# Halves of x made in the stage before, in two alternating homes, and the K/V stage without its barrier

### What does this kernel compute?

```python
def swiglu(xn, w_in, w_out):
    a, b = jnp.split(xn @ w_in, 2, axis=-1)
    return (jax.nn.silu(a) * b) @ w_out

# trunk, DEPTH = 2, D_MODEL = 1024, D_FF = 2816, all float32
for layer in range(2):
    if layer == 1:                     # shared keys and values
        kv = rmsnorm(x, kv_norm) @ kv_w        # 1536 columns; key parts normed and rotated
        ctx = build_context(...)       # compress: blocks of 32 rows of the cache, 16 apart,
                                       # times w1, gelu, times w2; the keys normed and rotated
    x = x + 0.5 * swiglu(rmsnorm(x, ffn_norm[layer, 0]), w_in, w_out)
    if layer == 0:
        mix = retention(rmsnorm(x, ret_norm), ...)   # 4 heads, 6144 columns in, 1024 out
    else:
        mix = nsa_mixer(rmsnorm(x, nsa_norm), ...)   # compressed, selected, window attention
    x = x + mix
    x = x + 0.5 * swiglu(rmsnorm(x, ffn_norm[layer, 1]), w_in, w_out)
```

### Which lines change?

The halves of x get two homes: a (with retention's buffers) and b (with the K/V buffers); `X_SPLIT` says which stage reads which. From the second stage on, a stage's halves are made during the output tiles of the stage before: ScalarE's `high` follows the tile's square, VectorE's `low` follows one tile later, in retention it is packed in the last four tiles, and for ffn2 one tile goes with each compression item. The last square and last low half stay in `norm_dve`. In kv the second page buffer now lies on `kraw` and the prompt's rearranged rows on two resting tiles; the barrier becomes waits on single semaphores, the eight copies of the prompt move up between two weight splits, and batch 1 of the pages is asked for before three of the four stores. The last keys' sums, spread and rotation move into ffn2's first pair of blocks.

```diff
-            xh_r, xl_r = sb(s, "xh_r", [P, KT, NT], F32R), sb(s, "xl_r", [P, KT, NT], F32R)
+            xh_a, xl_a = sb(s, "xh_a", [P, KT, NT], F32R), sb(s, "xl_a", [P, KT, NT], F32R)
...
+            xh_b, xl_b = sb(kvp, "xh_b", [P, KT, NT], F32R), sb(kvp, "xl_b", [P, KT, NT], F32R)
...
-                xh_f, xl_f = sb(s, "xh_f", [P, KT, NT], F32R), sb(s, "xl_f", [P, KT, NT], F32R)
...
+                pg0 = sb(s, "cmp_pages_0", [P, NPG, 512])
                 kraw = sb(s, "kv_raw", [P, 8, NT])
...
-                pg0 = sb(s, "cmp_pages_0", [P, NPG, 512])
...
-                with ExitStack() as s2:
-                    xh_k = sb(s2, "xh_k", [P, KT, NT], F32R)
-                    xl_k = sb(s2, "xl_k", [P, KT, NT], F32R)
-                pages_in = [pg0, sb(s, "cmp_pages_1", [P, NPG, 512])]
-                xp = sb(s, "cmp_prompt", [P, 2, G, 8, 32])
...
-                    xh_n = sb(s2, "xh_n", [P, KT, NT], F32R)
-                    xl_n = sb(s2, "xl_n", [P, KT, NT], F32R)
...
-                ah, al = sb(s, "ah", [P, KT, NT], F32R), sb(s, "al", [P, KT, NT], F32R)
...
+        xh_r, xl_r, xh_k, xl_k, xh_n, xl_n, ah, al = xh_a, xl_a, xh_b, xl_b, xh_b, xl_b, xh_b, xl_b
+        X_SPLIT = ((xh_b, xl_b), (xh_a, xl_a), (xh_a, xl_a), (xh_b, xl_b), (xh_b, xl_b), (xh_b, xl_b), (xh_a, xl_a))
+        X_GAIN = (G_FFN, G_RET, G_FFN + 8, G_KV, G_FFN + 16, G_NSA, G_FFN + 24)
+        pages_in = [pg0, kraw.rearrange("p a c -> p (a c)")[:, 0:NPG * 512].rearrange("p (j c) -> p j c", j=NPG)]
+        xp = [t.rearrange("p a c -> p (a c)")[:, 0:G * 8 * 32].rearrange("p (g t c) -> p g t c", g=G, t=8)
+              for t in (sq, xf)]
...
-        def high(act, xh, g0, k):
-            act.activation(xh[:, k, :], x[:, k, :], ACT.Copy, scale=gain[:, g0 + k:g0 + k + 1]).then_inc(xh_ready, 1)
-
-        def norm_act(act, n, m, xh, g0):
+        def high(act, m, k):
+
+            act.activation(X_SPLIT[m][0][:, k, :], x[:, k, :], ACT.Copy,
+                           scale=gain[:, X_GAIN[m] + k:X_GAIN[m] + k + 1]).then_inc(xh_ready, 1)
...
+        def low(dve, m, k):
+
+            xh, xl = X_SPLIT[m]
+            dve.wait_ge(xh_ready, 8 * m + k + 1)
+            dve.scalar_tensor_tensor(xl[:, k, :], x[:, k, :], gain[:, X_GAIN[m] + k:X_GAIN[m] + k + 1],
+                                     xh[:, k, :].bitcast(F32), ALU.mult, ALU.subtract).then_inc(xn_ready, 1)
...
-            else:
-                s = STAGES[m]
-                act.wait_ge(w_used, U0[s])
-                if m == KEPT:
-                    act.wait_ge(free[0], F0[s])
-                    act.wait_ge(free[1], F1[s])
-                    act.wait_ge(hq_out, I_Q)
-                high(act, xh, g0, 0)
-                if m in SQUARED:
-                    act.wait_ge(free[1], F1[s])
-                    square(act, m, KT - 1, 1, sq[:, 1, :])
-                    high(act, xh, g0, 1)
-                    split_high(act, U0[s] + 1, 1, UA)
-                for k in range(2 if m in SQUARED else 1, KT):
-                    high(act, xh, g0, k)
...
-            for k in range(KT):
-                low(k)
-                if m == 0 and k == 1:
-                    split_low(dve, 1, 1, UA)
-                if m == 0 and k:
-                    add_square(dve, m, k, k % 2)
-                if m in SQUARED and k == 0:
-                    add_square(dve, m, KT - 1, 1)
-                if m in SQUARED and k == 1:
-                    split_low(dve, U0[STAGES[m]] + 1, 1, UA)
...
+            if m == 0:
+                for k in range(KT):
+                    low(dve, m, k)
+                    if k == 1:
+                        split_low(dve, 1, 1, UA)
+                    if k:
+                        add_square(dve, m, k, k % 2)
+            elif m != KEPT:
+                add_square(dve, m, KT - 1, 1)
+                low(dve, m, KT - 1)
...
-        def first_pair_pe(pe, u, uses, hi, lo, m):
+        def first_pair_pe(pe, u, uses, hi, lo, m, before_second=None, between=None):
...
+                    if before_second:
+                        before_second()
                     take_block(pe, u + 1, 1, uses[1])
                 if m != KEPT and k == (KT - 1 if m == 0 else 4):
                     mean_pe(pe, m)
+                if between:
+                    between(k)
                 if k >= LAG:
                     j = k - LAG
...
+            xh, xl = X_SPLIT[m]
+            late = (last_keys_taken, last_keys_pe) if s == "ffn2" else (None, None)
...
-                    first_pair_pe(pe, ub, (f0, f1), xh_f, xl_f, m)
+                    first_pair_pe(pe, ub, (f0, f1), xh, xl, m,
+                                  before_second=late[0] and (lambda: late[0](pe)),
+                                  between=late[1] and (lambda k: late[1](pe, k)))
...
+            norm_act(act, n, m)
             stored(act, f)
-            norm_act(act, n, m, xh_f, G_FFN + 8 * f)
...
-                def outs(i, more=True):
-                    if more:
-                        split_high(act, ub + 24 + 2 * i, 0, UB if more == 2 else UA)
-                    end = h and m + 1 in SQUARED
-                    last_i = isinstance(i, int) and i == KT // 2 - 1
-                    if end:
-                        for k in range(1 if last_i else 2):
-                            act.wait_ge(free[k], (F0, F1)[k][s] + 15 * h + FH + i + 1)
-                            first = isinstance(i, int) and i == k == 0
-                            square(act, m + 1, 2 * i + k, k, r[:, :] if first else sq[:, k, :])
-                    if more and not (end and last_i):
-                        split_high(act, ub + 25 + 2 * i, 1, UB if more == 2 else UA)
+                def outs(i):
+                    split_high(act, ub + 24 + 2 * i, 0, UB)
+                    split_high(act, ub + 25 + 2 * i, 1, UB)
+
+                def outs_ahead(i, size):
+                    for k in range(2):
+                        split_high(act, ub + 24 + 2 * i + k, k, size)
+                        act.wait_ge(free[k], (F0, F1)[k][s] + 15 * h + FH + i + 1)
+                        square(act, m + 1, 2 * i + k, k, sq[:, k, :] if i or k else r[:, :])
+                        high(act, m + 1, 2 * i + k)
...
+                if h and not last:
+                    for i in range(KT // 2):
+                        outs_ahead(i, UB if i < KT // 2 - 1 else UA)
...
-                def outs(i, more):
+                def out(i, k):
+                    dve.wait_ge(w_used, ub + 23 + 2 * i + k)
+                    t = wide_d(x[:, ds(2 * i + k, 1), :])
+                    dve.scalar_tensor_tensor(t, bank2(2 * k), 0.5, t, ALU.mult, ALU.add).then_inc(free[k], 1)
...
+                def outs_ahead(i, more):
                     for k in range(2):
-                        if more == 2 and k == 0:
+                        j = 2 * i + k
+                        if more and k == 0:
                             split_low(dve, ub + 24 + 2 * i, 0, UB)
-                        if h and m + 1 in SQUARED and not (isinstance(i, int) and 2 * i + k < 2):
-                            add_square(dve, m + 1, 2 * i + k - 1, 1 - k)
-                        dve.wait_ge(w_used, ub + 23 + 2 * i + k)
-                        t = wide_d(x[:, ds(2 * i + k, 1), :])
-                        dve.scalar_tensor_tensor(t, bank2(2 * k), 0.5, t, ALU.mult, ALU.add
-                                                 ).then_inc(free[k], 1)
-                        if more == 2 and k == 1:
+                        if j > 1:
+                            add_square(dve, m + 1, j - 1, 1 - k)
+                        if j:
+                            low(dve, m + 1, j - 1)
+                        out(i, k)
+                        if more and k:
                             split_low(dve, ub + 25 + 2 * i, 1, UB)
-                        if more == 1 and not (k and h and m + 1 in SQUARED):
-                            split_low(dve, ub + 24 + 2 * i + k, k, UA)
+                        if not more:
+                            split_low(dve, ub + 30 + k, k, UA)
...
+                if h and not last:
+                    for i in range(KT // 2):
+                        outs_ahead(i, i < KT // 2 - 1)
...
             for i in range(4):
-                if more or i < 3:
-                    split_high(act, u0 + 12 + 2 * more + i, i % 2, UA)
-                for k in range(0 if more else 2 - i // 3):
+                if more:
+                    split_high(act, u0 + 14 + i, i % 2, UA)
+                for k in range(0 if more else 2):
+                    if k:
+                        split_high(act, u0 + 12 + i, i % 2, UA)
                     act.wait_ge(free[k], (a0, a1)[k] + (5, 4)[k] + i)
                     square(act, 2, 2 * i + k, k, sq[:, k, :] if i or k else r[:, :])
+                    high(act, 2, 2 * i + k)
...
+                    if not more and i > 1:
+                        for j in ((0, 1), (2, 3), (4,), (5, 6))[2 * i + k - 4]:
```

(152 more changed lines are left out.)

9 lines of the change are left out of this document (3 added, 6 removed).

### What did one profiled run look like?

The page is one execution under the profiler, slowest core; times in us unless marked ns, Lnnn a source line. Parts: engine busy times, 40 slices in busy tenths (PEclk is TensorE's granted clock), DMA queues, the critical chain, the costliest instruction groups (busy, mean ns, idle before and its releaser), DMA issues.

```text
span 3021.9 us, 52444 instructions
## 1 busy us (share of the span) xinstructions
PE 2855.9 (95%) x21215; PEld 2636.8 (87%) x21215; DVE 1372.5 (45%) x1999; ACT 761.1 (25%) x1164; POOL 205.5 (7%) x298
## 2 busy tenths in 40 slices
PE   7999999999999899999999999999978867999999
PEld 7999998787877699999988899999955546999999
DVE  4434433535354644344432442444568843543342
ACT  3211222222222222122313221222235522321121
POOL 0000003212121000000002000000010031000000
PEclk9999999999999899999999999999979989999999
DMA  3222222334242323222326122232140064222222
GB/s 113 81 86 77 91 90 91 119 119 146 93 166 70 119 79 95 71 83 95 110 65 240 56 86 81 77 94 76 56 154 1 2 201 135 70 83 87 75 86 89
DMA packets 83119, 287.58 MB, mean 95 GB/s; under 512 B 10464, under 2 KB 18720, under 8 KB 82352
## 3 DMA queue, kind: packets, MB, share of 16 engines
q1 hardware_dynamic: 64224, 212.37, 22.3%
q0 software_dynamic: 18768, 73.42, 7.1%
HBM read 260.97 MB, written 33.16 MB: 97 GB/s over the span
## 4 chain that ended last, share of the span: by engine, by line
PE 85%; DVE 6%; issue 2%; DMA 2%; ACT 2%; POOL 1%; POOLq 1%; ACTq 0%; DVEq 0%
PE ps L426 71%; PE ps L643 4%; DVE att_stats L1730 1%; PE ps L1264 1%; PE ps L1240 1%; DVE probs L1742 1%; PE ps L694 1%; PE ps L1632 1%; DVE probs_T L1752 1%; DMA out_state_s<-sample_state 1%; DMA sample_state<-in_state 1%; ACT w_high L304 1%; PE ps L1117 1%; DMA cmp_pages<-in_pages_cmp 1%; PE ps L686 1%
## 5 line engine op out<-in xcount | busy, mean ns | idle before, releaser
L309 DVE TENSOR_TENSOR w_low<-w_staged,w_high 128x1024 fp32r<-128x1024 f32 (+1 forms) x334 | 443.4, 1328 | 540.1 <-ACT w_high L304 530.2
L304 ACT ACTIVATE w_high<-w_staged 128x1024 fp32r<-128x1024 f32 (+1 forms) x334 | 372.3, 1115 | 1068.6 <-PE ps L426 941.0
L426 PE MATMUL ps<-xh_f,w_high 128*128 128x288 f32 x2816 | 612.0, 298 | 29.1 <-DVE xl_f L404 20.6
L426 PE MATMUL ps<-xl_f,w_high 128*128 128x288 f32 x2816 | 609.3, 297 | 0.0
L426 PE MATMUL ps<-xh_f,w_low 128*128 128x288 f32 x2816 | 609.0, 297 | 0.0
L426 PEld LDWEIGHTS ps<-xh_f,w_high 128*128 128x128 f32 x2816 | 457.2, 190 | 33.1 <-issue 24.2
L426 PEld LDWEIGHTS ps<-xl_f,w_high 128*128 128x128 f32 x2816 | 456.9, 190 | 0.0
L426 PEld LDWEIGHTS ps<-xh_f,w_low 128*128 128x128 f32 x2816 | 456.5, 190 | 0.0
L426 PE MATMUL ps<-hl,w_high 128*128 128x288 f32 x1408 | 302.7, 296 | 0.0
L426 PE MATMUL ps<-hh,w_low 128*128 128x288 f32 x1408 | 302.6, 296 | 0.0
L426 PE MATMUL ps<-hh,w_high 128*128 128x288 f32 x1408 | 302.6, 296 | 0.0
(11 more groups left out here) (371 smaller groups left out, 3620.4 us busy)
## 6 DMA issues: line engine op xcount, KB each, us to landing
w_staged<-in_wa SPq DMA_DIRECT2D x270, 512.0 KB, 3.6
w_staged<-in_wb SPq DMA_DIRECT2D x64, 704.0 KB, 4.0
sample_state<-in_state POOLq DMA_DIRECT2D x32, 512.0 KB, 7.1
out_state_s<-sample_state POOLq DMA_DIRECT2D x32, 512.0 KB, 4.3
cmp_pages<-in_pages_cmp POOLq DMA_DIRECT2D x36, 256.0 KB, 4.7
cmp_pages<-in_pages_cmp SPq DMA_DIRECT2D x28, 256.0 KB, 4.6
k_pages<-in_pages_k SPq DMA_DIRECT2D x32, 128.0 KB, 3.5
v_pages<-in_pages_v POOLq DMA_DIRECT2D x32, 128.0 KB, 3.8
```

What stands on the lines that cost most here:

```text
L304: act.activation(wh[:, slot, 0:size], wf[:, slot, 0:size], ACT.Copy).then_inc(hi_ready, 1)
L309: dve.tensor_tensor(wl[:, slot, 0:size], wf[:, slot, 0:size], wh[:, slot, 0:size].bitcast(F32), ALU.subtract).then_inc(lo_ready, 1)
L426: mm = pe.matmul(ps[:, out + h, 0:HALF], w[:, slot, cols:cols + P], m[:, h * HALF:(h + 1) * HALF], start=(first and n == 0), stop=(last an ...
```

### How long did it take before?

| what | value |
|---|---|
| time, median of 3 runs (lowest, highest) | 3025.99 us (3011.61, 3028.83) |
| span of the profiled execution | 3021.9 us |
| TensorE (PE) busy | 2855.9 us, 95% of the span |
| weight load (PEld) busy | 2636.8 us, 87% |
| VectorE (DVE) busy | 1372.5 us, 45% |
| ScalarE (ACT) busy | 761.1 us, 25% |
| GpSimd (POOL) busy | 205.5 us, 7% |
| TensorE waiting for low halves of x at line 404, ffn stages | 20.6 us, 8 times, longest 12.2 (the program's start) |
| DMA | 287.58 MB, mean 95 GB/s |
| share of the ending chain on PE line 426 (all hi/lo products) | 71% |

### Did it help?

Faster: a run takes 1.2% less time than it did.

The changed kernel takes 2985.75 us (median of 4 runs, 2984.81 to 2987.05), against 3023.51 us for the kernel before on the same chip: ratio 0.9882, 95% interval 0.9855 to 0.9909. The profiled execution spans 2985.4 us against 3021.9.

The account below looks back on a forecast made before the run. TensorE works 95% of the time, so the kernel moves only where it idles or is clocked lower: seven places, about 47 us. Returns sum to about 39 us (1.3%), giving 2987 us, range 2971 to 3001.

Parts of the forecast that it names:

- Stage changes: At ret, kv, nsa and ffn3: TensorE passes over with no gap and stays at 2.4 GHz, returning 3.0, 3.8, 5.2, 6.4 us.
- the lower clock of the stage starts: At the seven places: clock loss, length times one less the granted clock, counted with idle; together about 47 us.
- ffn1, forecast 4.3 us: Change from retention to ffn1: VectorE's added work exceeds a tile of about 3.2 us, so 4.3 of 7.2 us return.
- half a microsecond: After the first pair in feed-forward stages: mean, root and reciprocal end near the pair's end, leaving about half a microsecond's wait.
- K/V stage, forecast 5 us: Before the compression: barrier goes, second page batch comes earlier, prompt's copies fit VectorE's waits; 5 of 6.9 us return.
- that rhythm: In the compression: the later batches of pages keep their rhythm, so 5 of 6.9 us return.
- the last keys inside ffn2's first pair: At ffn2's start: the last keys' products move inside the first pair of blocks, returning 11 of 14 us.
- The stronger fear: Unpaused TensorE granted 1.2 GHz longer, or stalled by crowded VectorE tails: 78 us cost, about 3065 us; chance of slower 0.03.

### Why was the prediction right?

The kernel was forecast at 2987 us and takes 2985.75, 37.8 us less than before. The main cause is the one named: the halves of x are made during the stage before, so TensorE passes from one stage to the next without a pause, or with a shorter one. With the halves of five stages made at the stage start again, and all else left as changed, the kernel took 3009.2 us, so this part alone is worth 23.4 of the 37.8 us. The gains below are read from the traces before and after, each as the lead that the same matmul gained from one place to the next.

- **Stage changes, forecast 3.0, 3.8, 5.2 and 6.4 us at ret, kv, nsa and ffn3.** Measured: 3.8, 4.0, 5.8 and 6.2. At the first three TensorE went over without idle time and with its clock at 1.00; at ffn3 0.8 us of waiting stayed. With the halves put back at the stage starts these four cost 3.8, 3.8, 5.9 and 5.7 us.
- **Lower clock belongs to the pause.** The forecast counted the lower clock of the stage starts as part of what comes back. Making TensorE wait at each stage's start for all eight tiles of halves, with no other work added, cost 31.0 us, of which 21.6 were pauses and the rest the clock: behind a pause of 3.95 us at ffn3 a matmul of 128x288 started every 0.24 us (1.2 GHz) and not every 0.13 (2.4 GHz). The Trainium skill, "TensorE: Matmul & The Clock Gate", section "HAM oscillation — how this bites in real kernels", tells of waits that bring TensorE back to its lower clock each time; the trace agrees for the five pauses of 3.95 to 5.8 us (0.86 to 0.93 behind them), while behind pauses of up to 1.8 us the clock fell at ffn1, nsa and ffn3 (0.91, 0.87 and 0.84) and stayed at 1.00 at kv.
- **ffn1, forecast 4.3 us because VectorE's work in retention's last tiles exceeds a tile.** Measured 4.1. In the changed kernel TensorE waits there 3.3 us in two pieces: 1.15 for the second block's low half, which VectorE makes late, as forecast, and 2.1 after the first pair, where the forecast had half a microsecond. The change had put ScalarE's wait for the stores behind the root, and its table load came to stand behind the gate product; with that wait ahead of the root again, 2.1 became 0.8.
- **K/V stage, forecast 5 us.** Measured 5.6 by the third item, of which 1.6 were lost again by the last, where TensorE waits longer for the pages. The forecast took that rhythm as fixed and free. With the barrier and the late page requests put back, the last item came 4.0 us later and the kernel took 2988.9 us.
- **The step that was mis-sized: the last keys inside ffn2's first pair, forecast 11 of 14 us, measured 6.1.** Two things were off. The 14 us were too many: they were counted as idle time plus the whole stretch's loss of clock, but of the 13.7 us at the lower clock TensorE was busy in only 8.8, which makes 7.3 + 4.4 = 11.7 us to be had. And a new stop came: the products fitted between the tiles, but VectorE did the last keys' two final steps before the gate product of the first block, and ScalarE loaded its table only after it. The two pushed the third block's weights back, TensorE stood for 4.1 us, and the clock of 0.89 over the next 15.4 us took 1.5 more. With the last keys' products alone put back ahead of the pair, the third block started 4.5 us later; the other 3.1 of the 7.6 us up to that block came with ffn2's halves of x, made during the compression. With the last keys' rotation product one tile earlier, and VectorE's steps with it, the stop was 2.5 us. A table load is 1.28 us in this trace. The Trainium skill, "ScalarE: Activation LUTs", section "What ACT_TABLE_LOAD costs", states about 1283 ns; the trace agrees.
- **What the forecast did not have, and what evened it out.** ffn1 and ffn3 read x from another place in SBUF, where the same products are faster, about 4.5 us for both; with the halves made at the stage start, moving only that place back made each of the two stages 2.3 us longer. Retention's body was 1.4 us shorter, where the clock fell once before (granted clock 0.89 from 505 to 520) and not after (1.00 at the same products). Against that the clock was lower between the gates and the attention, 2.8 us, and ffn0 was 1.2 us longer. The forecast terms sum to about 39 us, and those places gave about 34; the unforeseen ones added about 2.5 (36.5 us of span in the profiled pair). So that the total came within 2 us of the forecast is partly luck: single terms were off by up to 5 us, and gains that nobody had forecast filled part of the gap.

The stronger fear, that crowded VectorE tails or an unpaused TensorE would cost more than was gained, did not come true: TensorE's mean granted clock rose from 0.975 to 0.981.

### What carries over to other kernels?

Where a tensor is prepared for the next stage tile by tile as it becomes final, do the preparation in the stage that makes it: the engines that do it had time to spare there in this kernel, and the pause that goes takes its low-clock tail with it. When idle time and a lower clock are summed for an estimate, count the clock only over the time in which the engine is busy. When work of another chain is slipped into such a seam, look at the order on the helper engines as well as at the gap on TensorE; an in-order VectorE with the slipped work ahead of the urgent step left a new wait of 4.1 us, of which 1.6 went when the step was moved one tile. Judge parts of 2 to 5 us by marks in the traces, since times of whole runs of one kernel spread over 10 us and more.

### What did the runs show of the hardware?

- Products that read x's halves from home a are faster by 0.8% than the same from home b: 672 matmuls in 88.7 us against 89.5 in ffn1 and ffn3 of every trace at a granted clock of 1.00, and it follows the home when the stage is moved (ffn3 407.3 and 409.6 us). Only the address differs; which property of it matters was not tried.
- Now and then a whole feed-forward stage runs faster at the same granted clock. The body of ffn2 in two kernels with the halves of x made at the stage start, first one where it ran so, then one where it did not:

```profile
1674.50:1875.80 201.30, 201.30 (x1537) 201.30 (x1538) 80.82 (x91) 38.03 (x38) 0.00 (x0) 0.99 0.27 86
```

```profile
1680.70:1882.00 201.30, 201.30 (x1499) 201.30 (x1500) 79.63 (x91) 38.03 (x38) 0.00 (x0) 0.99 0.26 84
```

  1537 matmuls against 1499 in 201.3 us, 2.5%, and 400.9 us from the stage's third block on against 411.1. The profiled execution of the first of the two took 2996.56 us against its median of 3009.19, mostly by this. It was seen once in ffn2 and, in another kernel, once in ffn0; its cause is open.
- The stretch between the gates and the attention had 4.06 us of idle time before and after the change, and a clock of 0.88 and 0.74. In the profiles of the six other kernels that stretch took between 0.3 us less and 1.6 us more than in the kernel before. Why the clock differs there was not settled.
